# Small matmuls of a hybrid recurrent and mixture-of-experts layer, issued as two column halves

### Which function is being tuned?

```python
# one layer, 16 meta tokens + 512 tokens, D = 1024, float32
h    = layer_norm(concat(meta, x))
proj = h @ w_in + b_in                 # q, f, v, g_out, lru_x, lru_g, gate_hg, gate_lru
# HGRN2, per head (8) and chunk of 64 tokens:
#   o = scores @ v + (q * exp(b)) @ S;   S = exp(b_last) * S + k'^T @ v
# RG-LRU, per block (8): r = sigmoid(x @ w_a + b_a), i = sigmoid(x @ w_x + b_x), then a linear scan
merged = sigmoid(gate_hg) * y_hg + sigmoid(gate_lru) * y_lru
h    = layer_norm(alpha * h + merged @ w_out)
s    = sigmoid(h @ router_w)           # 64 experts, the best 6 of each token
h    = layer_norm(alpha * h + shared_swiglu(h) + sum_of_6(w_e * swiglu_e(h)))
```

### Which lines change?

Three groups of matmuls are issued as two each. The weights' 128 columns are cut into 0 to 63 and 64 to 127, and each half writes its own 64 partitions of the same output. The moving operand is the same for both halves. No buffer and no wait is changed.

```diff
+column_halves = (slice(0, P // 2), slice(P // 2, P))
...
                     for i in range(2):
-                        last = pe.matmul(B7[:, 32 + 16 * i:48 + 16 * i], lw[s][:, i], xc[:, 0:META],
-                                         start=True, stop=True)
+                        for of in column_halves:
+                            last = pe.matmul(B7[of, 32 + 16 * i:48 + 16 * i], lw[s][:, i, of], xc[:, 0:META],
+                                             start=True, stop=True)
                     last.then_inc(pe_sem["ri_done"], 1)
...
                     for c in range(NCH):
-                        last = pe.matmul(outs[c], S[:, c], q_st[:, c * CHUNK:(c + 1) * CHUNK], start=False,
-                                         stop=(c // 2 == TT - 1), skip_group_check=True)
+                        for of in column_halves:
+                            last = pe.matmul(outs[c][of], S[:, c, of], q_st[:, c * CHUNK:(c + 1) * CHUNK],
+                                             start=False, stop=(c // 2 == TT - 1), skip_group_check=True)
                     last.then_inc(pe_sem["out_done"], 1)
...
             for k in range(KB):
-                last = pe.matmul(R[:, t * E:(t + 1) * E], h1T[:, k, t * P:(t + 1) * P], rw[:, k],
-                                 start=(k == 0), stop=(k == KB - 1))
+                for of in column_halves:
+                    last = pe.matmul(R[of, t * E:(t + 1) * E], h1T[:, k, t * P + of.start:t * P + of.stop], rw[:, k],
+                                     start=(k == 0), stop=(k == KB - 1))
```

### What did one profiled run look like?

How to read it: one execution, slowest core, us unless ns; L and a number is a source line. 1 busy time by engine, 2 the same in 40 slices (tenths; PEclk the granted TensorE clock), 3 DMA queues, 4 the chain that set the end, 5 groups by cost and what they waited for, 6 DMA issues and landing times.

```text
span 1166.0 us, 18892 instructions
## 1 busy us (share of the span) xinstructions
PE 1127.2 (97%) x6928; PEld 698.6 (60%) x6928; DVE 735.6 (63%) x1298; ACT 442.9 (38%) x692; POOL 207.1 (18%) x113
## 2 busy tenths in 40 slices
PE   5999999999999999999999999999999999999996
PEld 4879797978888888645643444444444444444443
DVE  8868585858585848585564555555555555555556
ACT  6757565656565656501101122211222212122214
POOL 1433333333342423300010000000000000000000
PEclk9999999999999999999999999999999999999998
DMA  6121212121212121319549999999999999999972
GB/s 237 42 109 42 108 41 108 41 108 44 105 47 101 55 93 42 139 53 402 223 180 406 419 418 420 419 420 421 420 419 420 417 414 417 412 416 415 414 330 81
DMA packets 48295, 286.24 MB, mean 245 GB/s; under 512 B 8994, under 2 KB 10530, under 8 KB 16528
## 3 DMA queue, kind: packets, MB, share of 16 engines
q1 hardware_dynamic: 43088, 272.96, 57.6%
q0 software_dynamic: 5184, 12.98, 2.9%
HBM read 287.62 MB, written 4.19 MB: 250 GB/s over the span
## 4 chain that ended last, share of the span: by engine, by line
PE 52%; DVE 2%; ACT 1%; issue 0%; DVEq 0%
PE pair L1404 21%; PE pair L1467 11%; PE pair L1457 9%; PE pair L901 3%; PE pair L171 2%; PE pair L1066 1%; PE pair L1080 1%; PE pair L1415 1%; PE pair L1059 1%; DVE acc L1612 0%; ACT first L1533 0%; DVE table L1289 0%; PE pair L864 0%; PE pair L1053 0%; DVE left L1290 0%; DVE Sb L851 0%
## 5 line engine op out<-in xcount | busy, mean ns | idle before, releaser
L377 PE MATMUL pair<-hT,w_parts 128*128 128x264 f32 (+1 forms) x2112 | 377.0, 338 | 1.0 <-DVE hT L637 0.5
L377 PEld LDWEIGHTS pair<-hT,w_parts 128*128 128x128 f32 x2112 | 320.8, 189 | 47.1 <-issue 4.0
L224 POOL TENSOR_TENSOR w_parts<-w_raw,w_parts 128x1024 fp32r<-128x1024 f32 x66 | 167.3, 2536 | 310.2 <-ACT w_parts L218 296.8
L1556 DVE TENSOR_TENSOR acc<-acc,pair 128x512 f32<-128x512 f32 x272 | 165.7, 682 | 38.5 <-PE pair L1457 38.5
L1404 PE MATMUL pair<-raw,xgT 128*64 128x512 f32 x768 | 170.1, 595 | 0.0
L893 POOL DMA_INDIRECT xg<-h_rows,idx x36 | 35.8, 993 | 529.4 <-DVE idx L887 461.3
L1404 PEld LDWEIGHTS pair<-raw,xgT 128*64 128x64 f32 x768 | 53.3, 137 | 115.8 <-issue 115.8
L1516 ACT ACTIVATE y_hi<-pair,small 128x512 fp32r<-128x512 f32 x70 | 48.1, 687 | 192.0 <-PE pair L1467 192.0
L1547 DVE TENSOR_TENSOR act_a<-act_s,pair 128x256 f32<-128x256 f32 x35 | 14.8, 422 | 167.6 <-ACT act_s L1509 167.6
L1509 ACT ACTIVATE act_s<-pair 128x256 f32<-128x256 f32 x35 | 13.4, 384 | 224.5 <-PE pair L1404 224.5
L1467 PE MATMUL pair<-raw,aT 128*32 128x512 f32 x768 | 87.4, 595 | 0.0
(11 more groups left out here) (296 smaller groups left out, 1316.8 us busy)
## 6 DMA issues: line engine op xcount, KB each, us to landing
raw<-in_w_gate_up SPq DMA_DIRECT2D x96, 1024.0 KB
raw<-in_w_down SPq DMA_DIRECT2D x48, 1024.0 KB
first<-in_w_gate_up SPq DMA_DIRECT2D x44, 1024.0 KB
w_raw<-in_w_in SPq DMA_DIRECT2D x36, 1024.0 KB, 6.7
first<-in_w_down SPq DMA_DIRECT2D x22, 1024.0 KB
xin<-in_x SPq DMA_DIRECT2D x4, 512.0 KB, 4.8
ws_gu<-in_ws_gate_up SPq DMA_DIRECT2D x1, 2048.0 KB, 9.4
h_rows<-acc SPq DMA_DIRECT2D x4, 512.0 KB, 14.5
```

Source lines behind the costliest of these rows:

```text
L224: pool.tensor_tensor(w[:, n % PARTS, 1], w_raw[:, n // 2, n % 2], w[:, n % PARTS, 0].bitcast(F32), ALU.subtract).then_inc(sem("w_lo_ready" ...
L377: last = pe.matmul(o, w[:, n % PARTS, pw, k * P:(k + 1) * P], hT[ph][:, k, of], start=(k == 0 and m == 0), stop=(k == KB - 1 and m == 2))
L1556: v.tensor_tensor(part, part, SUM[g], ALU.add).then_inc(sem("sum_free"), 1)
```

### What were the times without the change?

| | before |
|---|---|
| three runs | 1169.02, 1169.12, 1170.75 us |
| median | 1169.12 us |
| span of the profiled execution | 1166.0 us |
| TensorE matmul busy | 1127.2 us (97%), 6928 instructions |
| TensorE weight load busy | 698.6 us (60%) |
| VectorE, ScalarE, GpSimd busy | 735.6, 442.9, 207.1 us |
| granted TensorE clock, mean | 0.995 |
| one head (58.0 us from 76.0) | TensorE 57.05 busy, VectorE 42.53 |

### What did the forecast say?

TensorE, busy 97% of the span, was taken as the bound, so savings in a head count eight times. Terms of 3.2 + 0.8 + 0.4 = 4.4 us, taken down to 4, gave 1165.1 us, range 1161.5 to 1169.0.

### Faster or slower?

Run time went down by 0.68%.

Over six runs each, the changed kernel took a median of 1161.53 us (1159.98 to 1163.90) and the kernel before 1169.07 us. The ratio is 0.9932 with a 95% interval of 0.9910 to 0.9954: faster by 5.4 to 10.5 us. In a later set of runs the same kernel took 1163.71 against 1169.21 us: 5.5 us between the medians, and 6.2 us by the ratio of 0.9947 (0.9927 to 0.9966).

The account below looks back on a forecast made before the run.

Parts of the forecast that it names:

- Bound by TensorE, so a head's saving counts eight times: Whole kernel: TensorE is busy 97% of the span, so TensorE time saved in a head comes off the end eight times.
- The rate of the halves, 35 to 52 ns an instruction and likely 43: Chunk states and meta gates: twice the instructions at 35 to 52 ns each, where whole-array ones start one per 110 to 111 ns.
- The meta gates, 0.8 us over eight heads: Meta gates in each head: 4 x 110 = 0.44 us becomes 8 x 43 = 0.34, saving 0.8 us over eight heads.
- The logits of the first three tiles save nothing: Router: the 48 logit instructions before the last 16 save nothing, since the transposes after them wait for VectorE's rows.
- The last tile's logits save 0.4 us: Router: the last logits' 16 instructions lie bare before the routing and save 0.4 us.
- VectorE may absorb part: Each head waits for VectorE once, which may absorb part of the saving; the 4.4 us was taken down to 4.
- The sum: Whole kernel: 3.2 + 0.8 + 0.4 = 4.4 us saved, taken down a little to 4.
- its first term: Chunk states in each head: 1.78 us becomes 1.38, saving 3.2 us in all (0.9 to 5.2 over the two rates).
- The other side, halves that don't overlap, 75 ns an instruction and a slower kernel: Chunk states: load and stream in turn, 2.4 us, 5 us more over the heads, about 1174 us; chance of over 0.2% slower 0.11.

### Why the direction was right and the forecast gain too small

**The main cause.** The changed kernel's median is 7.5 us below the one before, and in a later set of runs 5.5 us. The cause is that the chunk states' small matmuls now alternate between the two column halves of the array. The projection that follows them starts 1.09 us after their start instead of 1.81 us, in each of eight heads: 8 x 0.72 = 5.8 us. With this part alone split, a head of full clock took 57.0 us instead of 57.7; with everything split, 56.9. When the same instructions ran through one half first and then through the other, the stretch took 1.83 us and the kernel 1170.25 us against 1169.65 for the one before: of this gain nothing was left.

**Bound by TensorE, so a head's saving counts eight times: right.** TensorE is busy 96% of the span after the change, and undisturbed heads shortened by 0.8 us, which is the sum of the two stretches (0.72 + 0.1).

**The rate of the halves, 35 to 52 ns an instruction and likely 43: this step failed.** Alternating between the halves, the chunk states start one instruction per 28 ns, below the lower bound. The term was forecast at 3.2 us and measured 5.8. Both bounds are averages over two parts of the array that work side by side, and the forecast took them as the price of one instruction. The 35 ns came from the scores, whose instructions load 64 columns of weights and stream 16. Eight in a row share a half, and the next eight overlap them only in part. The first five of the kernel before's, all in one half (timeline from 354.29 to 354.54):

```profile
354.29 0.37 PEld L427 LDWEIGHTS pair<-q_in,k_in 128*64 128x64 f32 x5
```

That is one per (0.37 - 0.14)/4 = 58 ns within a half. The chunk states with one half at a time stream 64 columns and also start one per 58 ns within the half (13 loads in 0.83 us). So within a half it isn't the number of moving columns that sets the pace. What the two have in common is the load of 64 columns of weights. In the whole array it is the same with 128: one per 110 ns with 16 moving columns and one per 111 ns with 64. The 52 ns came from row halves in turn, each with a full 128 columns of weights to load; a pair of them takes 2 x 52 = 104 ns, about one such load.

The two column halves load and work at the same time. A pair of chunk states therefore takes about one load of 64 columns, 2 x 28 = 56 ns, where the whole-array form took 111 ns for the same work. An estimate from this: the 15 steps between 16 pairs, at 58 ns, make 0.87 us, and with the 0.21 us from the last of these loads (306.88) to the projection's first (307.09) it is 1.08 us, beside the measured 1.09. The forecast reasoned that two halves stream at once in the experts' matmuls, and then did not use it.

The Trainium skill, "TensorEngine Tiling (Array Packing)", section Key Properties, says that different tiles can load weights and run matmuls in parallel. By that the trace agrees: 28 ns an instruction with the halves in turn, 58 ns within one half. The Trainium skill, "TensorE: Matmul & The Clock Gate", section LDWEIGHTS (loading the stationary operand), has the load take the number of weight columns over 1.2, in ns. For 128 columns that is 107 ns, and the 110 ns of the whole-array gates agree. For 64 columns an estimate by it is 53 ns, and the 58 ns within a half are near it.

**The meta gates, 0.8 us over eight heads: right in total, by two errors that cancel.** From the 512-column gates to the scores it is 0.1 us less per head; with only gates and logits split a head of full clock took 57.6 us instead of 57.7. The rate within them was again underrated: 24 ns an instruction and not 43, so that from the first meta gate to the scores it is 0.26 us instead of 0.44. But the first meta gate now starts 1.91 us after the 512-column gates and not 1.83, since its load starts 0.95 us after the last whole-array load, instead of 0.43. The kernel before has a like pause one step later: its first load of the scores comes 0.22 us after the last one of the meta gates, which themselves are 0.11 us apart, so a quarter of the 0.44 us was this pause and not the fourth load.

The late first load is what the Trainium skill, "TensorEngine Tiling (Array Packing)", says under Key Properties, that a change of tiling mode drains the engine; the trace agrees with its 0.95 us.

**The logits of the first three tiles save nothing: right.** They ended early, and the last tile's transposes still began after VectorE's rows, with 0.78 us of bare wait before them.

**The last tile's logits save 0.4 us: not seen.** They themselves became 0.7 us shorter, but the shared projection behind them then had to wait 0.72 us for the load of its weights. From the last transposes to that projection it is 4.15 us after and 4.11 us before. The forecast had looked at what the transposes wait for and not at this load. It took 9.4 us from issue to landing before, which left 0.7 us to spare, and 10.2 us after; over eight profiled executions of seven kernels, with the logits whole or split, it took 9.1 to 10.2 us. With a load of 9.4 us the projection could have started some 0.7 us earlier, so how much is lost depends on the load in each execution. With the logits alone split the kernel took 1170.24 us, ratio 1.0012 (0.9994 to 1.0029), which is no gain, and is too coarse to rule out one of 0.4 us.

**VectorE may absorb part: wrong.** TensorE's wait for the convolution's output was 8.2 us in all before and 8.1 us after. The VectorE work behind it starts from TensorE's own results, and moved along with it.

**The sum.** Terms of 5.8, 0.8 and 0 make 6.6 us. The first measurement of 7.5 us holds 6.6 in its interval (5.4 to 10.5 us). The profiled executions differ by 1166.0 - 1160.8 = 5.2 us, and the changed kernel's had one more fall of the granted clock in it, at about 1.5 us: 6.7 us. The second set of runs, put to an equal mean clock at 0.9 us for each 0.001 of it, has 6.7 us too. The forecast of 4 us was short by its first term, by 2.6 us; the 0.4 us that it counted for the last logits and the 0.4 us that it took off for VectorE cancel.

**The other side, halves that don't overlap, 75 ns an instruction and a slower kernel: it did not occur.** With one half at a time an instruction took 52 ns on average and not the feared 75, and the kernel stayed level with the one before (ratio 0.9997).

### What carries over to other kernels?

When a run of whole-array matmuls has few moving columns, measure the distance between starts: if it stays near 110 ns for 16 and for 64 columns, it is the weight load that one pays. Splitting each into two column halves then pays only if neighbours in the instruction stream use different halves; here a pair cost about one load of 64 columns, 58 ns, instead of one of 128. When you take the rate of tiled matmuls from a trace, look at which half each one uses: an average over two halves that overlap in part is neither the rate of one half nor that of two in turn. Before counting such a saving, look at what the next instruction waits for, since a shorter stretch can end on a transfer or another engine's rows.

### What did the runs show of the hardware?

The granted clock fell to half, the 1.2 GHz level, for a few microseconds now and then, in a different head from one execution to the next. In the kernel before's profiled execution it fell in one head, in the changed kernel's in two. Those heads took 58.42 and 58.52 us instead of 56.9, so one fall costs about 1.5 us. The same groups of instructions in two heads of the changed kernel, the last line at full clock:

```profile
296.53 1.76 PEld L441 LDWEIGHTS pair<-vt,kT 64*128 64x128 f32 x14
298.51 6.09 PEld L380 LDWEIGHTS pair<-hT,w_parts 128*128 128x128 f32 x24 [0.22 <-issue]
...
355.06 0.96 PEld L441 LDWEIGHTS pair<-vt,kT 64*128 64x128 f32 x14
```

The chunk sums' 14 loads took 1.76 us there and 0.96 us at full clock. The same kernel by windows around its other fall (window, length, busy us of each engine with its number of instructions, granted clock, DMA share, GB/s):

```profile
236.00:238.10 2.10, 2.10 (x54) 1.96 (x51) 0.29 (x1) 2.05 (x5) 0.64 (x1) 1.00 0.90 382
238.10:241.50 3.40, 3.40 (x19) 2.88 (x19) 1.65 (x6) 3.37 (x4) 0.00 (x0) 0.57 0.02 5
241.50:246.00 4.50, 4.50 (x20) 3.57 (x20) 4.36 (x7) 0.26 (x1) 0.00 (x0) 0.95 0.00 0
```

In both of these heads TensorE had run the scores, 16 moving columns at a time, just before the clock fell. It runs them in every head, and the clock held in most, so this alone doesn't say when it falls. It also fell in the router, where TensorE had been waiting. In the kernel with one half at a time, from shortly before the last transposes (555.66) on:

```profile
553.00:556.00 3.00, 1.49 (x34) 1.35 (x35) 2.57 (x2) 0.68 (x1) 0.00 (x0) 0.95 1.03 434
556.00:559.00 3.00, 1.89 (x12) 1.49 (x12) 0.00 (x0) 1.31 (x2) 0.00 (x0) 0.50 0.96 399
559.00:562.00 3.00, 3.00 (x34) 2.37 (x33) 0.71 (x4) 2.20 (x3) 0.00 (x0) 0.50 0.98 408
```

TensorE was busy 1.49 of the 3 us in the first window, and the clock was at half in the next two. Within a set, runs of one kernel differ by 4 to 13 us from the fastest to the slowest, and the mean clock of a run accounts for 69% of the variance. At equal clock the kernel with the chunk states alone is 5.4 us faster, where its median shows 3.5 us.

Whether the shorter logits make a fall in the router more likely stays open. In the single profiled executions four of five with split logits had one there or right behind it, and one of three with whole logits; the mean clock of the runs was lower with logits alone (0.9917), with gates and logits (0.9909) and with one half at a time (0.9912), but also with chunk states alone (0.9916), and not in the changed kernel itself (0.9931, and 0.9943 in its first six runs).
